# Differential attention: the values of a pair of query tiles in one step instead of two

## The edit

All ten key blocks of a pair are multiplied in the even step, in one accumulation; the odd step multiplies no values. ScalarE copies the whole sum out; VectorE's addition, its semaphore and the last step of the pipeline are gone. The first transposes of an odd step wait for the copy, those of an even step for the residue that read the bank.

```diff
-    STEPS = range(-3, N + 2)
-    HALF = (range(0, KB // 2), range(KB // 2, KB))
+    STEPS = range(-3, N + 1)
...
         def bank_a_read(engine, n):
-            p, half = divmod(n - 3, 2)
-            engine.wait_ge(o_added if half else o_copied, p + 1)
+            if n % 2:
+                engine.wait_ge(o_copied, (n - 1) // 2)
+            else:
+                engine.wait_ge(lo_ready, CHUNKS * (n - 1) + 1)
...
-                sp.wait_ge(o_added, 2 * (m + 1))
+                sp.wait_ge(o_copied, 2 * (m + 1))
...
             def values(n):
-                p, half = divmod(n - 2, 2)
+                p = (n - 2) // 2
                 h, pair = divmod(p, QT // 2)
                 s = h % 2
...
+                pe.wait_ge(lo_ready, CHUNKS * n + 1 if n < N else CHUNKS * N)
+                for j in range(KB):
                     for x, y in ((v_hi, aT_hi), (v_hi, aT_lo), (v_lo, aT_hi)):
                         last = nc.tensor.matmul(bank_a[:, 0:2 * P], x[:, s, j], y[:, p % 2, j],
-                                                start=(j == HALF[half][0] and x is v_hi and y is aT_hi),
-                                                stop=(j == HALF[half][-1] and x is v_lo))
+                                                start=(j == 0 and x is v_hi and y is aT_hi),
+                                                stop=(j == KB - 1 and x is v_lo))
                 last.then_inc(o_ready, 1)
...
-                if n >= 2:
+                if n >= 2 and n % 2 == 0:
                     values(n)
...
                 if i == 0 and n % 2 == 0 and n >= 4:
-                    act.wait_ge(o_ready, n - 2)
+                    act.wait_ge(o_ready, (n - 2) // 2)
...
             def out(n):
                 p = (n - 2) // 2
                 m, i = divmod(p, 2)
-                act.wait_ge(o_ready, n - 1)
+                act.wait_ge(o_ready, p + 1)
...
-            def add(n):
-                p = (n - 2) // 2
-                m, i = divmod(p, 2)
-                o = o_sb[:, m % 2, 2 * i * P:2 * (i + 1) * P]
-                dve.wait_ge(o_ready, n - 1)
-                dve.wait_ge(o_copied, p + 1)
-                nc.vector.tensor_tensor(o, bank_a[:, 0:2 * P], o, ALU.add).then_inc(o_added, 1)
...
-                if n >= 2 and n % 2:
-                    add(n)
```

More of the change, by code:

```diff
@@ L2300, in differential_attention @@
         turned, hi_ready, lo_ready = sem("turned"), sem("hi_ready"), sem("lo_ready")
-        o_ready, o_copied, o_added = sem("o_ready"), sem("o_copied"), sem("o_added")
+        o_ready, o_copied = sem("o_ready"), sem("o_copied")
         o_stored = [sem(f"o_stored{i}") for i in range(2)]
@@ L2378, in values @@
             def values(n):
-                p, half = divmod(n - 2, 2)
+                p = (n - 2) // 2
                 h, pair = divmod(p, QT // 2)
                 s = h % 2
[L2382 to L2390, removed]
+                if pair == 0:
+                    pe.wait_ge(v_loaded[s], 32 * (h // 2 + 1))
+                pe.wait_ge(lo_ready, CHUNKS * n + 1 if n < N else CHUNKS * N)
+                for j in range(KB):
                     for x, y in ((v_hi, aT_hi), (v_hi, aT_lo), (v_lo, aT_hi)):
                         last = nc.tensor.matmul(bank_a[:, 0:2 * P], x[:, s, j], y[:, p % 2, j],
-                                                start=(j == HALF[half][0] and x is v_hi and y is aT_hi),
-                                                stop=(j == HALF[half][-1] and x is v_lo))
+                                                start=(j == 0 and x is v_hi and y is aT_hi),
+                                                stop=(j == KB - 1 and x is v_lo))
                 last.then_inc(o_ready, 1)
```

## What the kernel has to compute

```python
def diff_attend(q, k, v, lam):
    s = jnp.einsum('bqhzd,bkhzd->bhzqk', q, k).astype(jnp.float32)
    p = jax.nn.softmax(s, axis=-1)
    a = p[:, :, 0] - lam * p[:, :, 1]
    return jnp.einsum('bhqk,bkhe->bqhe', a.astype(v.dtype), v)
```

## The kernel as it stood

| | before |
|---|---|
| median of 3 runs | 2660.18 us (2658.41 to 2670.77) |
| profiled execution, its span | 2672.52 us, 2670.5 us |
| TensorE busy in the span | 2356.1 us (88%) |
| VectorE, ScalarE, GpSimd busy | 42%, 36%, 32% |
| first to last product of values | 2127.8 to 2487.7 us |
| 2300 to 2350 us: TensorE, VectorE, ScalarE, GpSimd busy | 48.82, 44.70, 37.31, 37.98 us |
| granted TensorE clock there | 1.00 |

### Profiler output for the unedited kernel

The page is one execution under the profiler, slowest core; times in us unless marked ns, Lnnn a source line. Parts: engine busy times, 40 slices in busy tenths (PEclk is TensorE's granted clock), DMA queues, the critical chain, the costliest instruction groups (busy, mean ns, idle before and its releaser), DMA issues. The chain is left out here.

```text
span 2670.5 us, 31794 instructions
## 1 busy us (share of the span) xinstructions
PE 2356.1 (88%) x12468; PEld 1944.7 (73%) x12468; DVE 1133.2 (42%) x1952; ACT 957.2 (36%) x1780; POOL 865.9 (32%) x689
## 2 busy tenths in 40 slices
PE   5999476989799999999996987998999699999596
PEld 4899244977688888888885765877788588888255
DVE  4454474761322222222223244543210488888233
ACT  5434443871322112211123133221121376776330
POOL 2432152443222122312212115111111377776330
PEclk8999676999899999999997987999999899999798
DMA  4365633531111111201102103443451533533411
GB/s 127 80 166 139 219 113 100 146 76 59 51 60 50 37 48 56 63 28 48 52 16 72 32 16 91 118 107 99 122 146 67 163 88 101 148 92 79 157 48 71
DMA packets 223509, 237.25 MB, mean 89 GB/s; under 512 B 63576, under 2 KB 158312, under 8 KB 223360
## 3 DMA queue, kind: packets, MB, share of 16 engines
q1 hardware_dynamic: 155520, 195.36, 25.5%
q10 hardware_dynamic: 67840, 39.86, 5.4%
HBM read 170.06 MB, written 65.10 MB: 88 GB/s over the span
## 5 line engine op out<-in xcount | busy, mean ns | idle before, releaser
L1850 POOL TENSOR_TENSOR mlp_w_lo<-mlp_stage,mlp_w_hi 128x512 fp32r<-128x512 f32 x128 | 163.5, 1293 | 511.7 <-ACT mlp_w_hi L1862 511.3
L2478 DVE TENSOR_REDUCE da_low_score<-da_scores 128x1 f32<-128x1280 f32 x128 | 190.0, 1485 | 29.3 <-PE da_scores L2360 29.3
L326 PE MATMUL mlp_down<-mlp_w_hi,mlp_h_hi 128*128 128x512 f32 x512 | 199.2, 389 | 0.0
L326 PE MATMUL mlp_down<-mlp_w_lo,mlp_h_hi 128*128 128x512 f32 x512 | 199.2, 389 | 0.0
L326 PE MATMUL mlp_down<-mlp_w_hi,mlp_h_lo 128*128 128x512 f32 x512 | 199.2, 389 | 0.0
L1910 DVE TENSOR_TENSOR residual<-residual,mlp_down 128x512 f32<-128x512 f32 x128 | 87.9, 687 | 244.0 <-PE mlp_down L326 244.0
L2461 POOL TENSOR_TENSOR da_prob<-da_prob 128x1280 f32<-128x1280 f32 x64 | 188.3, 2942 | 5.3
L308 POOL TENSOR_TENSOR dp_w_lo<-dp_stage,dp_w_hi 128x512 fp32r<-128x512 f32 x64 | 82.2, 1288 | 332.1 <-ACT dp_w_hi L297 331.9
L2360 PE MATMUL da_scores<-da_k_hi,da_q 128*128 128x512 f32 (+1 forms) x384 | 152.0, 396 | 30.2 <-DMA da_k_lo<-dk_lo 26.2
L1862 ACT ACTIVATE mlp_w_hi<-mlp_stage 128x512 fp32r<-128x512 f32 x128 | 77.5, 621 | 269.3 <-PE mlp_down L326 226.0
L2419 ACT ACTIVATE da_prob<-da_scores,da_low_score 128x1280 f32<-128x1280 f32 x128 | 170.5, 1332 | 7.4 <-DVE da_low_score L2478 7.3
(11 more groups left out here) (383 smaller groups left out, 6557.7 us busy)
## 6 DMA issues: line engine op xcount, KB each, us to landing
mlp_stage<-in_w_mlp_up SPq DMA_DIRECT2D x64, 256.0 KB, 2.9
mlp_stage<-in_w_mlp_down SPq DMA_DIRECT2D x64, 256.0 KB, 3.0
dp_stage<-in_da_w_in SPq DMA_DIRECT2D x64, 256.0 KB, 3.2
gla_ada_w<-in_ada_w SPq DMA_DIRECT2D x12, 1024.0 KB, 5.1
da_k_hi<-dk_hi SPq DMA_DIRECT2D x32, 320.0 KB, 9.8
da_k_lo<-dk_lo SPq DMA_DIRECT2D x32, 320.0 KB, 11.3
dq<-dp_out_hi ACTq DMA_DIRECT2D x32, 256.0 KB, 3.7
da_q<-dq SPq DMA_DIRECT2D x16, 512.0 KB, 8.8
```

What stands on the lines that cost most here:

```text
L326: last = nc.tensor.matmul(out, x, y, start=(n == 0), stop=(n == total - 1))
L1850: nc.gpsimd.tensor_tensor(w_lo[:, which, k], stage[:, n % SLOTS], w_hi[:, which, k].bitcast(F32), ALU.subtract).then_inc(w_lo_ready, 1)
L2478: nc.vector.tensor_reduce(out=low_score[:, n, z:z + 1], in_=scores[z][:, 0:K], op=ALU.min, axis=AX.X).then_inc(low_score_ready, 1)
```

## On the chip

New time over old: 1.0077, so slower.

The changed kernel takes 2681.68 us (median of 6 runs, 2675.06 to 2687.89) against 2658.64 us: slower, ratio 1.0077 with a 95% interval of 1.0058 to 1.0097, that is 15 to 26 us. 2678 us, range 2658 to 2694, were predicted.

What follows compares the result with a forecast made beforehand. The prediction took TensorE and VectorE to be both nearly full. The new order adds 27 us over 31 pairs and earlier loads give back perhaps 9, net about 18 more: 2678 us, range 2658 to 2694.

Steps and rivals of the forecast that it cites:

- The prediction's sum for the order: Pair of one long and one short step: 12.1 us instead of 11.24, so 27 us more over 31 pairs.
- the first residue of the next tile: On VectorE after the row minimum: 0.64 us, after which the long products can start, at 8.55 us.
- VectorE's idle time: Behind the long products VectorE has too little queued and idles about 2 us per pair.
- The prediction's strongest way to a faster kernel: VectorE's queue does not drain, TensorE's 10.4 us per pair sets the pace, loads' waits go: 2630 us; faster 0.11.
- the loads: Loads of the head after next start about 2 us earlier, saving perhaps 9 of 26.2 us of waiting for keys.

## Review

### Why the prediction was right

The direction, the size and the mechanism held; one term was too large, one wait was named wrongly, and one sum was added up wrongly by a little.

- **The main cause.** Putting all thirty products of a pair of tiles into one step leaves a short step with no values, in which TensorE must wait for a chain over VectorE and ScalarE (row minimum, residues, exponential), and a long step in which VectorE runs out of work. TensorE's wait ahead of transposes for a residue (the low part, on VectorE, that frees their PSUM bank) grows from 0.8 to 24.0 us, and a pair takes 12.2 us instead of 11.3. The cause is shown from both sides: six more products added to each short step of the changed kernel, 21.8 us of TensorE work, cost nothing beyond the noise (2678.36 against 2681.68 us) and fill that wait, down to 1.3 us; six fewer in each long step give 22.6 us (2659.11 us), the whole of their 22.5. With the reloads of queries, keys and values left out of both kernels, the difference between them is 29.7 us by the medians and 28.2 us from first to last product.
- **The prediction's sum for the order.** From the end of the long product it counted 4.4 us to the second residue, 6.1 to the weights' ratio, 8.55 to the next long product and 12.1 for the pair. The trace of the changed kernel has 4.4, 6.2, 8.6 and 12.2. Over 31 pairs 27 us were forecast; 28.2 were measured. But its own terms (6.1, and then 0.42, 1.49 and 0.64) come to 8.65 and not 8.55; added up rightly they give 12.2 us per pair, some 30 us for the order and 21 instead of 18 net, so part of the close fit is luck. The count works here because it follows VectorE's instructions in their program order from one trace, instead of adding up busy times.
- **Which wait starts the long product.** The prediction named the first residue of the next tile, behind VectorE's second row minimum; it ends about 8.5 us after the end of the previous long product. The trace shows a twin chain that ends 0.1 us later: row minimum, exponential and then the first score map, which TensorE executes ahead of the values. The scores wait for the exponential (15.1 us, 37 times), the values for a residue almost never (1.7 us, twice; 18.1 us in 49 times before). The number held because the two chains are nearly equal, which the prediction had not worked out.
- **VectorE's idle time.** About 2 us per pair behind the long products were forecast; 2.26 us stand in the timeline, and VectorE's wait for the high part of the transposes grows from 19.7 to 76.0 us, 1.8 per pair. The prediction's strongest way to a faster kernel was that VectorE's queue would not drain and TensorE's own work, put at 10.4 us per pair, would set the pace: the queue drains, and the pair takes 12.2 us.
- **The term that was mis-sized: the loads.** The prediction took 9 us off, since the changed kernel starts the reloads earlier. The traces bear the mechanism out: the changed kernel's has no wait for keys after the start, and leaving the reloads out gains it nothing (2683.13 against 2681.68 us). But the waits that could be saved were read from one execution that had 8.4 us of them; a second profile of the kernel before has 3.4 us, and without reloads it gains 2.9 us by the medians (2653.47 against 2656.33 us), which is not clear of the noise. So the net is 28.2 less about 3, 25 us, inside the 15 to 26 us of the timed runs, whose medians differ by 23.0; 18 were forecast. The time of 2678 us fits the measured 2681.68 more closely than the difference does, since it was reckoned from 2660.18 us and the kernel before then measured 2658.64.
- **What the change removes.** VectorE loses the 32 additions, 13.3 us of busy time. What that was worth is not shown: no run leaves out the additions without moving the products, so the 28.2 us are the cost of the new order less whatever the additions had cost.

The page "Perfetto Trace Analysis" of the Trainium skill, section "Identifying the Most-Contended Engine", says that the busy share of matmuls is not a good measure of how close a kernel is to roofline. No run here compares that share with a peak; what the runs show is narrower: at the same pace of the stage TensorE was busy for 46.90 us of 50, or for 49.43 with the six products added to each short step, so the share alone did not say what set the pace.

### What to carry to other kernels

In this software pipeline over several engines, a step is as long as the slowest chain in that step, not as the average of two steps: the products moved to the other step were paid in full where they arrived, and given back only as far as the other engines let the emptied step shrink. So count both steps apart, following each engine's instructions in program order from one row of the timeline to the next, before work is gathered to save an operation; and ask whether the operation saved (here 0.4 us of VectorE per pair, against 0.9 us lost) lies on a chain at all, and for how much. A wait for a transfer that is to be won back should be read from more than one execution.

### What was not expected of the hardware

The time that TensorE waits for reloaded keys is not the same in two executions of the same kernel: 8.4 us in 5 waits in one profile of the kernel before, 3.4 us in 4 waits in another. Whether both ran on the same chip is not on record, so this may be a difference of chips as well as of executions. The 19 runs of that kernel on one chip lie between 2650.96 and 2661.61 us; how much of that spread is these waits was not measured.
